# Hybrid decode step: late key tiles requested first, last dilated class before the importance product

## The chip, the cores and the metric

The kernel runs on one core of one Trainium2 chip. The metric is the device time of one execution in microseconds (us). TensorE multiplies matrices, VectorE, ScalarE and GpSimd do the work between products, and the sync engine (SyncE, "SPq" where its queue of instructions is meant) mostly asks for transfers from the chip's memory. Each engine takes its own instructions strictly in the order in which they are written; engines meet only at semaphores.

## The reference

One inference step of two layers for a prompt of 512 positions and a sample group of 8 sequences with 8 new positions each, on top of 2048 past positions. Each layer has two token mixers side by side, an output projection and an MLP. The change touches the sample group's mixers alone:

```python
# mixer A, sparse attention, for each of the 8 sequences
kvc = _compress(concat([gather(pool_cmp), kv_c]))       # paged rows -> 127 compressed tokens
p_cmp = softmax(q . kvc_k + alibi)
imp = sums of p_cmp over a query group and over each block's compressed tokens
top_i = top_k(imp + forced blocks, 16)                  # which blocks of 64 keys are read
o_sel = attention over the selected blocks;  o_win = attention over the last 512 keys
# mixer B, dilated attention, for each of the 8 sequences
for win, dil in ((128, 1), (512, 4), (2048, 16)):
    outs, lses += attention over every dil-th key of the last win
o_dil = outs combined by their softmax denominators
```

All data are fp32.

## The kernel before

The kernel handles a layer in stages: input projection, prompt attention, then a loop over the 8 sequences of the sample group (here called batches), then the output projection and the MLP of all rows together. The first seven batches of a layer run in a hardware loop (`Fori`), the last one is written out after it. Every engine has its own program with its own copy of this loop, and nothing but the written order and the semaphores sets what comes when.

A batch on TensorE is the function `batch` (from line 1228). It computes the dilated mixer's scores against 13 key tiles into one bank: tiles 0 to 4 come from `kda`, tiles 5 to 8 from `kdb`, and tiles 9 to 12, the late ones, are loaded over tiles 0 to 3 in `kda` as soon as these are used. `dilated_class(first)` issues 16 products for four tiles (line 1242). Its second call signals `kda_used`; its last call, for the late tiles, waits for the second landing in `kda` (`kda_ld`, line 1292) and signals `td_full`. Between them stand the compressed keys and values (lines 1266 and 1272), the compressed, window and new-key scores (lines 1279 to 1284), and the importance product (line 1290), which waits for `s_gs`, VectorE's scaling of the group sums. Behind them come the transposes of the compressed probabilities (line 1296), the scores of the selected branch (line 1302), transposes of probabilities (lines 1312 and 1320), the dilated outputs (line 1334), the window outputs (line 1343) and the transposes of the selected branch's probabilities (line 1353). At line 1360 TensorE waits for all 16 raw pages of the next batch and starts to compress them (line 1223); the selected branch's outputs (line 1369) and the batch's output (lines 1381 and 1386) stand within this compression, which ends the batch.

VectorE takes a batch in this order: compressed and window scores, group sums, new-key scores, then from the importance product the choice of blocks (lines 1842 to 1851), and after it the dilated scores, which wait for `td_full` (lines 1856 to 1858). ScalarE exponentiates each set of scores (line 733).

The sync engine's loop asks for transfers. `page_numbers` (line 484) reads the 16 physical page numbers of the next batch from an SBUF tile into registers, one after the other. `load_raw` (line 487) asks for the raw pages of the compressed branch by these numbers. `load_dilated_k_rest` (line 510) waits for `kda_used` and asks for the late tiles. `load_dilated_k` (lines 505 and 506) asks for the next batch's `kda` and `kdb`, after `td_full` has told that the late tiles are used. The window tiles (line 502) and the values (line 513) follow after the outputs that use the present ones, and the 16 selected pages (line 487 again) after `oa_full`, the end of the selected branch's outputs. The raw pages of the next batch overwrite the present ones, which is why they wait for `h_full`, the end of the present batch's compression. All these transfers are in one hardware queue.

Of the kernel before, what the change touches and what calls it, by code (L numbers as in the profile page):

```python
# [88 lines left out]
ND_TILES, ND_A = 13, 5  # L89
# [98 lines left out]
def build(nc, i, o):  # L188
    ctx = ExitStack()
    with ctx:  # L190
# [3 lines left out]
        def load_sem(name, per):  # L194
            return Count(ctx, nc, name, per, 16)

        def ev(name, per):
            return Count(ctx, nc, name, per)
# [151 lines left out]
        kda_ld, kdb_ld = load_sem("dilated_ka_loaded", 2), load_sem("dilated_kb_loaded", 1)  # L350
        vd_ld = load_sem("dilated_v_loaded", 1)
        td_full, td_used = ev("bank01_full", TD_N), ev("bank01_used", TD_N - 1)
# [64 lines left out]
        def _(sp):  # L417
# [10 lines left out]
            with sp.Fori(0, DEPTH) as l:  # L428
# [54 lines left out]
                def page_numbers(b):  # L483
                    return [sp.value_load(pages[0:1, ds(b * NPG + g, 1)], min_val=0, max_val=POOL - 1) for g in range(NPG)]  # L484

                def page_rows(page, g, cache, dst, sem):
                    sp.dma_start(dst[:, g, :], i[cache][L, ds(page, 1)].rearrange("o q p f -> (o q p) f")).then_inc(  # L487
                        sem.sem, 16)

                def of_batch(name, b):  # L490
                    return i[name][L, ds(b, 1)].rearrange("o q p g f -> (o q p) g f")

                def load_raw(page, groups):
                    for g in groups:
                        page_rows(page[g], g, "cache_kv_cmp", raw.rearrange("p (g f) -> p g f", g=NPG), raw_ld)
# [8 lines left out]
                def load_dilated_k(b):  # L504
                    sp.dma_start(kda, of_batch("dilated_k", b)[:, 0:ND_A, :]).then_inc(kda_ld.sem, 16)
                    sp.dma_start(kdb, of_batch("dilated_k", b)[:, ND_A:ND_A + 4, :]).then_inc(kdb_ld.sem, 16)

                def load_dilated_k_rest(b):
                    sp.wait_ge(kda_used.sem, kda_used.at(l * NB + b, 1))
                    sp.dma_start(kda[:, 0:4, :], of_batch("dilated_k", b)[:, ND_A + 4:, :]).then_inc(kda_ld.sem, 16)  # L510
# [8 lines left out]
                page = page_numbers(0)  # L519
# [12 lines left out]
                load_dilated_v(0)  # L532
                with sp.Fori(0, NB - 1) as b:
                    it = l * NB + b
                    page = page_numbers(b + 1)
                    sp.wait_ge(h_full.sem, h_full.at(it, 2))
                    sp.sem_inc(waits_taken_sp, 1)
                    load_raw(page, range(0, 2))
                    load_dilated_k_rest(b)
                    load_raw(page, range(2, 9))  # L540
                    sp.wait_ge(td_full.sem, td_full.at(it, TD_SD + 1))
                    load_dilated_k(b + 1)
                    load_raw(page, range(9, NPG))
                    sp.wait_ge(win_pv.sem, win_pv.at(it, 1))
                    sp.wait_ge(od_full.sem, od_full.at(it, 1))
                    load_window(b + 1)
                    load_dilated_v(b + 1)
                    sp.wait_ge(oa_full.sem, oa_full.at(it, 1))
                    sp.sem_inc(waits_taken_sp, 1)
                    load_selected(page)  # L550
# [363 lines left out]
        def _(pe):  # L914
# [3 lines left out]
            def rows_transposes():  # L918

                for t in range(NT):  # L920
                    R = ROWS[t]
                    pe.wait_ge(x_ld[t].sem, x_ld[t].at(0, 1))
                    for half in range(2):
                        if t >= 2:
                            pe.wait_ge(x_put.sem, x_put.at(0, 2 * (t - 2) + half + 1))
                            pe.sem_inc(waits_taken_pe, 1)
                        B = bank[2 * (t % 2) + half]
                        for j in range(4):
                            k = half * 4 + j
                            last = tr(B[:, j * P:j * P + R], x_rows[0:R, t, k * P:(k + 1) * P], ident[0:R, 0:R])  # L930
                        last.then_inc(x_tr.sem, 1)

            def norm_sums(r, odd, B):

                ones, S = const["all_ones"][:], B[:, 400:400 + NT]
                pe.wait_ge(sq_add.sem, sq_add.at(r, 3))
# [35 lines left out]
            def unit_operands(u):  # L972

                kind, c, j = UNITS[u]
                B = hT if kind == "out" else xT if kind == "up" else uT[c % 2]
                T = t_d if kind == "up" or kind == "down" and c == 3 else t_h
                return (lambda h, k: B[:, 4 * h + k, 0:HALF], lambda k: B[:, 4 + k, HALF:TOK], lambda q, k: T[:, q, k, :])

# [204 lines left out]
            with pe.Fori(0, DEPTH) as l:  # L1183
# [44 lines left out]
                def batch(it, more):  # L1228
# [17 lines left out]
                    def dilated_class(first):  # L1246

                        for p in range(4):
                            for g in range(4):
                                last = dilated_scores(first + g, p)  # L1250
                        return last
# [19 lines left out]
                    for k in range(2):  # L1271
# [12 lines left out]
                    mm(B[low, 64:128], q_a, kns[:], start=True, stop=True, skip_group_check=True).then_inc(  # L1284
                        sc_full.sem, 1)

                    B = bank[SC_BANK[SC_IMP]]
                    pe.wait_ge(s_gs.sem, s_gs.at(it, 1))
                    pe.sem_inc(waits_taken_pe, 1)
                    mm(B[:, 0:P], gs[:], s_c, start=True, stop=True).then_inc(sc_full.sem, 1)  # L1290

                    pe.wait_ge(kda_ld.sem, kda_ld.at(it, 2))
                    dilated_class(ND_A + 4).then_inc(td_full.sem, 1)
                    pe.wait_ge(td_used.sem, td_used.at(it, max(TD_PTC - 1, 0)))
                    pe.sem_inc(waits_taken_pe, 1)
                    tr(bank[TD_PTC % 2][:, 0:64], s_c, ident[0:64, 0:64]).then_inc(td_full.sem, 1)
# [99 lines left out]
                with pe.Fori(0, NB - 1) as b:  # L1396
                    batch(l * NB + b, True)
# [638 lines left out]
```

## Time and profile before

| what | us |
|---|---|
| median of 3 runs | 2606.39 |
| lowest and highest | 2605.32 and 2615.37 |
| the profiled execution | 2605.86 |
| its span in the trace | 2604.0 |
| TensorE busy | 2439.6 |
| VectorE busy | 1023.8 |
| ScalarE busy | 598.9 |
| GpSimd busy | 504.4 |
| the sixteen batches, both layers, from the timeline | some 676 |

The profile is of one execution. Its span runs from the first to the last recorded instruction; times in the rows are counted from its start. "Busy" of TensorE counts time in which some matmul was in flight. The share of busy time is a mean over stages: which wait ends last at one place of a batch can only be read there. An instruction that waits has the length of its idle time and its releaser in square brackets behind it.

### The profile page before, as it was taken

The numbers are of one execution on the slowest core, as the hardware profiler recorded it, in microseconds if no ns is written. First come the engines' busy times: TensorE is split into PE (matmuls) and PEld (weight loads), VectorE is DVE, ScalarE is ACT, GpSimd is POOL, SyncE is SP. The second block draws the span as 40 slices with busy tenths as digits, with TensorE's granted clock in tenths as the row PEclk, the third lists the DMA queues.
The fourth block names the chain that finished last, engine by engine and source line by source line (L and its number), as shares of the span: only waits on it lengthen the run. The fifth ranks groups of instructions, "written<-read, shape, count | busy, mean of one in ns | idle before, by whom it ended". The sixth has DMA issues, their size and how long they took to land.

```text
span 2604.0 us, 44719 instructions
## 1 busy us (share of the span) xinstructions
PE 2439.6 (94%) x13806; PEld 1755.9 (67%) x13806; DVE 1023.8 (39%) x3087; ACT 598.9 (23%) x1498; POOL 504.4 (19%) x511
## 2 busy tenths in 40 slices
PE   7998999898989999999999989998898989999998
PEld 4545767676666777777745457677666667777776
DVE  2002776434345322335510147753434442323374
ACT  2101564111112332221111025530111123222202
POOL 0001010000004344434200011000000233433340
PEclk9997999898999999999999989999898999999999
DMA  9622001776775354544365310047676743544541
GB/s 329 232 104 91 1 0 66 259 286 229 289 268 204 133 201 167 198 178 152 150 242 177 134 51 1 0 174 271 227 285 231 283 178 151 199 178 159 202 167 37
DMA packets 126229, 448.23 MB, mean 172 GB/s; under 512 B 17665, under 2 KB 89218, under 8 KB 104962
## 3 DMA queue, kind: packets, MB, share of 16 engines
q1 hardware_dynamic: 118768, 433.23, 45.2%
q10 hardware_dynamic: 7314, 13.20, 1.4%
q8 instruction: 72, 1.18, 0.2%
q14 instruction: 75, 0.61, 0.1%
HBM read 435.76 MB, written 152.57 MB: 226 GB/s over the span
## 4 chain that ended last, share of the span: by engine, by line
PE 77%; SPq 7%; issue 6%; DVE 5%; DMA 3%; ACT 1%; DVEq 0%; ACTq 0%; POOLq 0%
PE bank L963 35%; PE bank L1046 15%; PE bank L1126 5%; SPq L487 4%; SPq L484 4%; PE bank L1154 3%; DMA zone<-in_dilated_k 3%; PE bank L1223 3%; PE bank L1334 2%; PE bank L1139 2%; PE bank L1302 1%; PE bank L1242 1%; PE bank L1369 1%; PE bank L1149 1%; PE bank L944 1%
## 5 line engine op out<-in xcount | busy, mean ns | idle before, releaser
L963 PE MATMUL bank<-zone,ring 128*128 128x288 f32 x1664 | 424.8, 407 | 8.0 <-DVE zone L1512 5.4
L1046 PE MATMUL bank<-ring,hT 128*128 128x512 f32 (+3 forms) x960 | 395.5, 566 | 6.8 <-ACTq L701 5.0
L963 PEld LDWEIGHTS bank<-zone,ring 128*128 128x128 f32 x1664 | 314.8, 190 | 101.0 <-DVE zone L1512 10.9
L963 PE MATMUL bank<-zone,w 128*128 128x288 f32 x1408 | 353.5, 406 | 0.0
L963 PEld LDWEIGHTS bank<-zone,w 128*128 128x128 f32 x1408 | 267.5, 190 | 73.9
L1046 PEld LDWEIGHTS bank<-ring,hT 128*128 128x128 f32 (+1 forms) x960 | 169.4, 181 | 200.6 <-issue 186.4
L1223 PE MATMUL bank<-ring,w 128*128 128x128 f32 x2048 | 239.6, 277 | 0.0
L1223 PEld LDWEIGHTS bank<-ring,w 128*128 128x128 f32 x2048 | 232.1, 192 | 2.4 <-issue 2.4
L812 POOL TENSOR_TENSOR w<-ring 128x512 f32<-128x512 f32 x72 | 97.2, 1350 | 552.0 <-PE bank L963 311.0
L680 ACT ACTIVATE zone<-zone,stat 128x32 f32<-128x32 f32 (+4 forms) x256 | 128.4, 502 | 165.2 <-DVE stat L1658 163.3
L617 ACT COPY zone<-bank 128x288 f32<-128x288 f32 x72 | 28.7, 399 | 562.8 <-PE bank L963 534.7
L1126 PE MATMUL bank<-zone 128*128 128x512 f32 (+3 forms) x384 | 150.0, 474 | 0.2
L1154 PE MATMUL bank<-zone 128*128 128x128 f32 (+1 forms) x960 | 141.8, 279 | 0.4
L963 PE MATMUL bank<-xT,ring 128*128 128x288 f32 x512 | 135.3, 407 | 1.9 <-ACT zone L617 1.9
L883 POOL TENSOR_TENSOR zone<-constants,stat 128x1024 f32<-128x1024 f32 x16 | 30.3, 1896 | 513.2 <-DVE stat L1851 513.2
L1154 PEld LDWEIGHTS bank<-zone 128*128 128x128 f32 x960 | 123.1, 193 | 8.5 <-issue 7.0
L1242 PE MATMUL bank<-zone 128*32 128x128 f32 (+1 forms) x1664 | 77.9, 319 | 47.4 <-DMA zone<-in_dilated_k 47.4
L1658 DVE CUSTOM_DVE_ANT_0 zone<-bank,zone 128x32 f32<-128x32 f32 (+4 forms) x256 | 106.5, 416 | 36.6 <-PE bank L1126 22.8
L963 PEld LDWEIGHTS bank<-xT,ring 128*128 128x128 f32 x512 | 97.1, 191 | 29.6 <-ACT zone L617 2.9
L733 ACT ACTIVATE zone<-zone,stat 64x128 f32<-64x128 f32 (+1 forms) x64 | 48.6, 760 | 286.1 <-DVEq L1882 83.8
L815 POOL TENSOR_TENSOR w<-w,ring 128x512 f32<-128x512 f32 x72 | 109.7, 1523 | 13.5 <-POOL w L812 13.5
L609 ACT ACTIVATE ring<-ring,gains 128x256 f32<-128x256 f32 x256 | 105.3, 495 | 0.0
(240 smaller groups left out, 2926.9 us busy)
## 6 DMA issues: line engine op xcount, KB each, us to landing
out_dil_s<-in_state_kv_dil SPq DMA_DIRECT2D x48, 2720.0 KB, 11.9
ring<-in_w_units SPq DMA_DIRECT2D x72, 1024.0 KB, 4.8
zone<-in_dilated_v SPq DMA_DIRECT2D x16, 3328.0 KB, 11.2
ring<-in_cache_kv_cmp SPq DMA_DIRECT2D x256, 128.0 KB, 4.4
ring<-in_cache_kv_sel SPq DMA_DIRECT2D x256, 128.0 KB, 5.8
zone<-in_dilated_k SPq DMA_DIRECT2D x32, 1024.0 KB, 7.4
ring<-in_w_in SPq DMA_DIRECT2D x10, 2048.0 KB, 8.0
zone<-in_dilated_k SPq DMA_DIRECT2D x16, 1280.0 KB, 5.5
```

The lines of the kernel that those rows point to most:

```text
L484: return [sp.value_load(pages[0:1, ds(b * NPG + g, 1)], min_val=0, max_val=POOL - 1) for g in range(NPG)]
L487: sp.dma_start(dst[:, g, :], i[cache][L, ds(page, 1)].rearrange("o q p f -> (o q p) f")).then_inc(sem.sem, 16)
L609: last = nc.scalar.activation(w_[:, h, k], w_[:, h, k], ACT.Copy, scale=gain_of(l * 2 + 1, 4 * h + k))
L680: nc.scalar.activation(p_sb[:, m % 4, 0:w], p_sb[:, m % 4, 0:w], ACT.Exp, scale=-1.0, bias=stat[:, 16 + m % 4:17 + m % 4], accum_out=stat[ ...
L815: nc.gpsimd.tensor_tensor(c_[:, 1], c_[:, 0], w_[:, 0], ALU.subtract).then_inc(s_comb.sem, 1)
L963: last = mm(dst[:, 0:HALF], lhs[:, k, :], rhs(k), start=first and k == 0, stop=(k == 3), skip_group_check=True)
L1046: last = mm(dst, hT[:, k, t * P:t * P + ROWS[t]], ring[:, n % 2, k * CH:k * CH + width], start=start and k == 0, stop=stop and k == KT - 1)
L1126: mm(bank[m % 2][:, 0:w], q[:, m % 4 * P:(m % 4 + 1) * P], kT[:, 0:w], start=True, stop=True).then_inc(a_s.sem, 1)
L1154: last = mm(dst, p_pt[:, m % 2, c * P:(c + 1) * P], v, start=(c == 0), stop=(c == w // P - 1))
L1223: last = mm(out[:, k, first:first + P], w1[:, s, j, :], rawt[:, :, s, k, j % 8, :], start=(j == 0 and k == 0), stop=(j == 15 and k == 1), ...
L1242: return mm(S[32 * g:32 * g + M, e * P:(e + 1) * P], strips[:, a, at:at + M], tile[:, p * P:(p + 1) * P], start=(j == 0 and p == 0), stop= ...
L1658: V.tensor_tensor_reduce(p_sb[:, m % 4, 0:w], bank[m % 2][:, 0:w], bias, -1.0, BIG, ALU.add, ALU.min, stat[:, 16 + m % 4:17 + m % 4]).then ...
```

## The change

Two things. In the sync engine's loop the request for the late key tiles is moved from behind the second raw page to the top of the loop, ahead of the reading of the next batch's page numbers, and the raw pages 0 to 8 are then asked for in one go. On TensorE the last dilated class, with its wait for the late tiles, is moved ahead of the importance product. No transfer and no computation is added or removed. The call of `load_dilated_k_rest` behind the loop, for the last batch of a layer, stays; the order on TensorE changes in all 16 batches.

```diff
@@ sync engine, loop over batches
                     it = l * NB + b
+                    load_dilated_k_rest(b)
                     page = page_numbers(b + 1)
                     sp.wait_ge(h_full.sem, h_full.at(it, 2))
                     sp.sem_inc(waits_taken_sp, 1)
-                    load_raw(page, range(0, 2))
-                    load_dilated_k_rest(b)
-                    load_raw(page, range(2, 9))
+                    load_raw(page, range(0, 9))
                     sp.wait_ge(td_full.sem, td_full.at(it, TD_SD + 1))
                     load_dilated_k(b + 1)
                     load_raw(page, range(9, NPG))
@@ tensor engine, batch
+                    pe.wait_ge(kda_ld.sem, kda_ld.at(it, 2))
+                    dilated_class(ND_A + 4).then_inc(td_full.sem, 1)
                     B = bank[SC_BANK[SC_IMP]]
                     pe.wait_ge(s_gs.sem, s_gs.at(it, 1))
                     pe.sem_inc(waits_taken_pe, 1)
                     mm(B[:, 0:P], gs[:], s_c, start=True, stop=True).then_inc(sc_full.sem, 1)
 
-                    pe.wait_ge(kda_ld.sem, kda_ld.at(it, 2))
-                    dilated_class(ND_A + 4).then_inc(td_full.sem, 1)
                     pe.wait_ge(td_used.sem, td_used.at(it, max(TD_PTC - 1, 0)))
```

## Rows read from the trace of the kernel before

**Rows 1.** The page: busy time, share of the span and instructions of each engine
```profile
PE 2439.6 (94%) x13806; PEld 1755.9 (67%) x13806; DVE 1023.8 (39%) x3087; ACT 598.9 (23%) x1498; POOL 504.4 (19%) x511
```

**Rows 2.** The waits of the whole run: total us, times, longest us
```profile
PE bank L1242 <- DMA zone<-in_dilated_k: 47.4, 14, 5.1
```

**Rows 3.** TensorE in order of time, layer 0's fifth batch: start us, us, line, operation
```profile
635.03 2.94 PE L1242 MATMUL bank<-zone 128*128 128x128 f32 x72
...
646.44 1.94 PE L1242 MATMUL bank<-zone 128*32 128x128 f32 x32 [3.36 <-DMA zone<-in_dilated_k]
...
651.54 0.66 PE L1320 MATMUL bank<-c_ident,zone 128*128 128x128 f32 x4
...
661.15 1.58 PE L1223 MATMUL bank<-ring,w 128*128 128x128 f32 x12
...
679.32 2.94 PE L1242 MATMUL bank<-zone 128*128 128x128 f32 x72
```

**Rows 4.** The sync engine's transfer requests in the same batch
```profile
639.92 0.91 SPq L487 DMA_DIRECT2D ring<-in_cache_kv_cmp  x2
641.15 0.33 SPq L510 DMA_DIRECT2D zone<-in_dilated_k  x1
641.71 3.73 SPq L487 DMA_DIRECT2D ring<-in_cache_kv_cmp  x7
648.62 0.33 SPq L505 DMA_DIRECT2D zone<-in_dilated_k  x1
...
660.42 0.38 SPq L513 DMA_DIRECT2D zone<-in_dilated_v  x1
```

**Rows 5.** Line 484, page numbers, 620 to 650: ns min/median/max, first and last start
```profile
L484 SPq TENSOR_LOAD <-pages x16: 262/264/276, 629.3 to 639.0; - x16
L484 SPq SEQ_ASSERT  x16: 18/18/18, 629.8 to 639.5; - x16
```

**Rows 6.** Landings: the fifth batch's last raw page, then the last batch's late tiles
```profile
L487 SPq DMA_DIRECT2D ring<-in_cache_kv_cmp x1: 333/333/333, 653.1 to 653.1; - x1
DMA to landing us min/median/max: 6.3/6.3/6.3
...
DMA to landing us min/median/max: 5.3/5.3/5.3
```

**Rows 7.** Layer 0's last batch: TensorE, then the request for its late tiles
```profile
768.07 2.94 PE L1242 MATMUL bank<-zone 128*128 128x128 f32 x72
...
781.80 0.65 PE L1320 MATMUL bank<-c_ident,zone 128*128 128x128 f32 x4 [0.29 <-ACT zone L733]
...
770.34 0.33 SPq L510 DMA_DIRECT2D zone<-in_dilated_k  x1
```

**Rows 8.** TensorE: start of layer 0's first batch, of layer 1's first and last
```profile
457.67 2.94 PE L1242 MATMUL bank<-zone 128*128 128x128 f32 x72
...
1736.26 2.94 PE L1242 MATMUL bank<-zone 128*128 128x128 f32 x72
...
2048.20 2.94 PE L1242 MATMUL bank<-zone 128*128 128x128 f32 x72
```

**Rows 9.** VectorE in layer 0's last batch: first and last step of the chain
```profile
776.74 0.29 DVE L1842 TENSOR_REDUCE topk<-bank 128x32 f32<-128x128 f32 x1
...
780.72 0.15 DVE L1858 TENSOR_REDUCE stat<-sm 128x1 f32<-128x2 f32 x1
```

**Rows 10.** Busy time by stretch: us, PE, PEld, DVE, ACT, POOL, granted clock, DMA share, GB/s
```profile
643.10:646.50 3.40, 0.06 (x4) 0.07 (x8) 2.35 (x14) 0.86 (x2) 0.00 (x0) 0.50 0.98 377
646.50:649.90 3.40, 3.40 (x37) 2.03 (x39) 1.30 (x8) 0.02 (x1) 1.89 (x1) 0.50 0.64 189
854.70:858.10 3.40, 3.40 (x9) 2.37 (x8) 1.01 (x3) 0.00 (x0) 0.00 (x0) 0.50 0.00 0
```

**Rows 11.** TensorE: eight products of line 963, at half clock and elsewhere
```profile
854.33 3.87 PE L963 MATMUL bank<-hT,w 128*128 128x288 f32 x8 [2.43 <-DVE zone L1571]
...
902.22 2.21 PE L963 MATMUL bank<-xT,ring 128*128 128x288 f32 x8
```

## The prediction

> **What bounds the kernel now.** I read the page first: TensorE is busy 94% of the span [rows 1], so a change is worth what it takes off or puts on TensorE's own order of work. Then the list of who waited for whom over the whole run: TensorE stands 47.4 us, in 14 gaps, for the late key tiles [rows 2]. That is all that the change can aim at, 1.8% of the time. Then one batch in order of time, the fifth of layer 0, since the loop repeats it: it begins at 635.03, runs the importance product (line 1290), stands 3.36 us until the late class (line 1242) can start at 646.44, reaches the first products of the next batch's compression (line 1223) at 661.15, and the next batch begins at 679.32, after 44.29 us [rows 3]. Last, the sync engine in the same batch: it asks for the late tiles only at 641.15, two pages into its list [rows 4]. Those two pages are not why it is late. Before them stand 16 reads of page numbers, from 629.3 to 639.5 [rows 5], 10.2 us in which the engine does nothing else. They begin before the batch does, while nothing that the engine waits for has happened yet, so now they run under TensorE's compression of the batch before.
>
> **Moving the late tiles ahead.** The new first statement of the loop waits for `kda_used`. In the last batch of a layer, where the engine comes early, the transfer is asked for at 770.34, 2.27 us into the batch that began at 768.07 [rows 7], and lands 5.3 us later [rows 6]. So in all batches the tiles are there at 2.3 + 5.3 = 7.6 us, where in the fifth batch the class started 11.4 us in [rows 3]. This part does what it says.
>
> **What it puts behind that wait.** On the sync engine the wait holds back everything after it: the 16 page numbers, all 16 raw pages, the next batch's `kda` and `kdb`, the window tiles, the values. The page numbers can no longer run before the batch. Counted from the batch's start: request at 2.3, its issue 0.35, page numbers from about 2.9 to 13.1 (10.2 us, [rows 5]), first raw page 0.4 later as now (639.5 to 639.92, [rows 4, 5]) at 13.5. Nine raw pages at (3.73 - 0.33) / 6 = 0.57 us each [rows 4] make 5.1, so `kda` is asked for at 18.6, against 648.62 - 635.03 = 13.6 now. Its wait for the late class has been over since 9.5. From that request to the landing of the last raw page it is 653.1 + 6.3 - 648.6 = 10.8 us now [rows 4, 6]; the same transfers in the same order give 29.4, and I write 29.5 for the step to the matmul. Bounds: 29.2, if the register work goes 0.3 faster, and 30.6, if the last of the nine pages are still in flight when `kda` is asked for, which they were not in the fifth batch, where the engine stood between 645.4 and 648.62 [rows 4]. The Trainium skill (DMA: Bandwidth & Descriptors, Latency and other measured facts) gives a floor of some 600 ns for such a register load; the trace has 10.2 / 16 = 0.64 us for one with its register arithmetic, and by the page the landing would come 0.6 us earlier.
>
> **When TensorE gets there.** Its other terms improve a little. The order written out is now late class, then importance product. Class at 7.6, product at 9.5 instead of 7.6. VectorE takes its pick of blocks first and the dilated scores after it, in that order as before. In the last batch this chain runs from 776.74 to 780.87, 4.13 us [rows 9], then the exponentials, and the transposes of line 1320 follow 0.93 later at 781.80 [rows 7]. From a product at 9.5 the chain starts near 10.15 (0.65 for the product and the hand-over is my guess, 0.3 either way; only the last batches' term below rests on it) and the transposes near 15.2. In the fifth batch they now start at 16.5 [rows 3]. So of the 3.8 us by which the class comes earlier only 1.3 reach line 1320; the moved product gives the rest back, since it was ready earlier. From there to line 1223 it is 661.15 - 651.54 = 9.6 us, so TensorE stands before the compression at 24.8. The last raw page lands at 29.5. **The new wait is 4.7 us, and it sits in front of line 1223.** Now that page lands at 659.4 and is 1.7 us early [rows 3, 6]. Queued behind the waiting matmuls are the selected branch's output products, `oa_full`, with it the sync engine's 16 selected pages, and the rest of the compression.
>
> **The sum.** From line 1223 to the next batch's start is 679.32 - 661.15 = 18.17 us, all TensorE's own work [rows 3]. New period: 29.5 + 18.2 = 47.7. The seven looped batches of layer 0 take 768.07 - 457.67 = 310.4, those of layer 1 take 2048.20 - 1736.26 = 311.9 [rows 7, 8]; the mean is 44.45. That is +3.25 each, 14 of them: +45.5 us. It applies to the first batch of a layer too, whose page numbers were read before the loop and are now behind the wait as well.
>
> The last batch of each layer has no page numbers. Its transfer is asked for at the same time as now, so only the new order counts: the product waits for tiles that land at 7.6 and for the class's 1.9 us. The VectorE chain starts 1.0 to 1.5 us later than now, and line 1320 with it. Twice 1.2: +2.5 us.
>
> **The clock.** After the 3.4 us stand of the fifth batch the granted clock is 0.50, the 1.2 GHz level, from 643.1 to 649.9, though the matmuls had resumed at 646.44 [rows 3, 10]: a tail of 3.4 us. Now that tail covers the late class and the scores behind it, where little is lost. In the changed kernel a stand of 4.7 us comes in front of dense 128-column products. Eight dense matmuls of line 963 took 3.87 us where the clock was 0.50 and 2.21 elsewhere [rows 10, 11], a factor of 1.75, so a full tail of 3.4 us costs 3.4 x (1 - 1 / 1.75) = 1.46 us. I take 1.4, as a little of the tail falls on the narrower output products. Bounds: 0 if the clock holds, 2.3 if the tail is half as long again. 14 x 1.4: +20 us. The Trainium skill (TensorE: Matmul & The Clock Gate, Why this matters for your kernels) warns in the same sense that a stand of the engine between bursts puts the clock back to its lower level; it speaks against this change, and the trace agrees with its 0.50.
>
> Together 45.5 + 2.5 + 20 = 68 us on the profiled execution's own 2605.86, which lies 0.5 from the median of 2606.39: **2674 us, 2.6% slower.**
>
> **The rivals.** *The clock holds.* For it: the output products and transposes before the stand keep TensorE fully busy, where now the stand follows a thin stretch. Against it: 0.50 after the 3.4 us stand [rows 10]. Time: 2606 + 48 = 2654.
>
> *The values crowd the pages.* In the fifth batch the window tiles and the values (line 513, thirteen tiles) are asked for last, the values at 660.42, a microsecond after the last raw page had landed [rows 4, 6]. TensorE would release them some 1.3 us earlier in the batch, and the sync engine, which asks for the last raw page at 18.6 + 653.1 - 648.6 = 23.1, gets to them at 24: within a microsecond of that page, five before it lands. If they share the DMA engines, the page lands up to 3 us later; with 2 it is 14 x 2 = 28 more, 2702. The Trainium skill (DMA: Bandwidth & Descriptors, Two DMAs through the same engine are not ordered) leaves this open, and no row here shows these two side by side. Most of the pages' bytes are ahead in the queue, which speaks against it.
>
> *Faster: the pages are in time after all.* This needs one thing, that the last raw page lands before TensorE stands at line 1223 at 24.8. Then each looped batch gains the 1.3 us of line 1320, the two first batches less, some 18 us in all: 2588. It is decided by the page numbers: 4.7 us would have to come out of the 10.2, or out of the 10.8 of transfers. Nothing in [rows 4 to 6] leaves room for that. Landing at 26.3 would make it even, within 0.5%.
>
> **How the numbers follow.** Forecast 0.66; clock holds 0.14; values crowd 0.10; pages in time 0.05; landing near 26.3, no difference 0.05. The likeliest case's own range is 14 x (2.9 + 0.9) + 2 = 55 to 14 x (4.1 + 2.0) + 3 = 88, so 2661 to 2694. To leave out no more than 2 in 10 it must reach down past the held clock, and halfway up to the crowded pages: 2645 to 2698. About 0.5%, 13 us, is what a measurement of this kernel can tell from no change. Faster 0.05, the same 0.05, slower 0.90.
>
> **What would show it.** Right: a wait of TensorE at line 1223 for a page of `in_cache_kv_cmp`, 14 times, 4 to 5 us each, where none is listed now; the late tiles requested 2.3 us into each batch and the class at about 7.6; page numbers from 2.9 to 13.1; a period of some 49 us; granted clock 0.50 just after 29.5. The wait for the late tiles falls to about 1.5 us each, between line 1283 and the class, and there are short new ones at lines 1312 and 1320 for VectorE and ScalarE. Wrong: if the reads of page numbers come before the request, or if the last raw page lands less than 27 us after the start, the sum falls. If the clock is 1.00 behind the stand, the 20 us fall alone.

## The result and the profile after

| | before | after |
|---|---|---|
| median, us | 2610.88 (4 runs) | 2694.31 (4 runs) |
| profiled execution, us | 2605.86 | 2693.23 |
| its span, us | 2604.0 | 2691.4 |
| TensorE busy, us | 2439.6 | 2479.4 |
| the 14 looped batches, us | 622.3 | 706.5 |

The changed kernel takes 1.0316 times the time of the one before (95% interval 1.0271 to 1.0361). Of the 87.4 us between the two profiled executions 84.2 lie in the looped batches: the seven of layer 0 now take 355.7 us and the seven of layer 1 take 350.9.

The waits of the whole run after the change (total us, times, longest). The 47.4 us of [rows 2] have become 23.7 in 16 gaps, and two large entries are new:

```profile
PE bank L1222 <- DMA ring<-in_cache_kv_cmp: 56.7, 14, 5.0
PE bank L1311 <- DVE stat L1857: 38.2, 16, 2.5
PE bank L1241 <- DMA zone<-in_dilated_k: 23.7, 16, 3.6
```

Most line numbers from here on are one lower than before: line 1222 is the compression, 1241 the dilated classes, 1301 the selected scores, 1311 and 1319 the transposes of probabilities, 1368 the selected branch's outputs. In the experiments they shift with each edit; the text names the role.

TensorE in layer 0's fifth batch after the change, which answers to [rows 3]:

```profile
655.73 2.94 PE L1241 MATMUL bank<-zone 128*128 128x128 f32 x72
...
662.82 1.08 PE L1241 MATMUL bank<-zone 128*32 128x128 f32 x32 [1.03 <-DMA zone<-in_dilated_k]
663.84 0.48 PE L1291 MATMUL bank<-zone,gs 64*128 64x128 f32 x2
...
664.35 1.95 PE L1301 MATMUL bank<-ring,q_s 128*64 128x512 f32 x8
668.82 0.49 PE L1311 MATMUL bank<-c_ident,zone 64*128 64x64 f32 x5 [2.52 <-DVE stat L1857]
669.59 0.67 PE L1319 MATMUL bank<-c_ident,zone 128*128 128x128 f32 x4 [0.29 <-ACT zone L732]
...
685.38 2.93 PE L1222 MATMUL bank<-ring,w 128*128 128x128 f32 x12 [3.37 <-DMA ring<-in_cache_kv_cmp]
688.24 3.08 PE L1368 MATMUL bank<-ring,zone 128*64 128x128 f32 x32
...
706.01 1.28 PE L1241 MATMUL bank<-zone 128*128 128x128 f32 x9
```

The class starts 7.1 us into the batch, where it stood until 11.4, and line 1319 starts 13.9 in instead of 16.5. None of it arrives at the end. The compression starts 29.65 us in instead of 26.1, and its first twelve products take 2.93 us instead of 1.58. The sync engine in the same batch, which answers to [rows 4 and 5]:

```profile
658.07 0.33 SPq L510 DMA_DIRECT2D zone<-in_dilated_k  x1
669.24 4.87 SPq L487 DMA_DIRECT2D ring<-in_cache_kv_cmp  x9
674.45 0.33 SPq L505 DMA_DIRECT2D zone<-in_dilated_k  x1
...
680.71 0.33 SPq L502 DMA_DIRECT2D zone<-in_window_tiles  x1
```

```profile
L484 SPq TENSOR_LOAD <-pages x16: 263/268/276, 658.6 to 668.3; - x16
```

The page numbers stand between the request for the late tiles and the first raw page, 658.6 to 668.8. In [rows 5] the same 10.2 us began six microseconds before the batch; now they begin 2.9 us after its start. The granted clock behind the stand (columns as in [rows 10]):

```profile
683.70:687.10 3.40, 1.72 (x8) 1.72 (x9) 0.00 (x0) 0.00 (x0) 0.00 (x0) 0.51 1.17 460
687.10:690.50 3.40, 3.40 (x28) 3.17 (x29) 0.00 (x0) 0.00 (x0) 0.00 (x0) 0.50 0.97 415
690.50:693.90 3.40, 3.40 (x36) 3.06 (x33) 0.35 (x1) 0.00 (x0) 0.00 (x0) 0.99 0.91 361
```

It is at 0.50, the 1.2 GHz level, until 690.5, five microseconds after TensorE resumed at 685.38. It had been there once before in the same batch, behind the stand of 2.52 us ahead of line 1311, where the first ten dilated outputs (line 1333) take 3.91 us:

```profile
669.90:673.30 3.40, 2.56 (x10) 0.72 (x11) 2.46 (x10) 0.00 (x0) 0.62 (x4) 0.53 0.71 201
673.30:676.70 3.40, 3.40 (x18) 0.79 (x14) 0.16 (x1) 0.77 (x1) 0.00 (x0) 0.50 0.83 228
```

### The profile page after: what moved, and what is told of

It is laid out like the page before. It is cut to its first block, busy times and chain, and to the rows that moved or that the text cites. A ratio compares the mean times of both kernels' runs of the same rounds, so it can differ in the third digit from the quotient of the medians.

```text
span 2691.4 us, 44719 instructions
## 1 busy us (share of the span) xinstructions
PE 2479.4 (92%) x13806; PEld 1781.0 (66%) x13806; DVE 1022.2 (38%) x3087; ACT 598.9 (22%) x1498; POOL 503.3 (19%) x511
## 4 chain that ended last, share of the span: by engine, by line
PE 64%; SPq 9%; issue 5%; DVE 4%; DMA 4%; ACT 1%; DVEq 0%; ACTq 0%; POOLq 0%
PE bank L962 34%; PE bank L1222 9%; PE bank L1045 7%; SPq L484 4%; SPq L487 4%; DMA ring<-in_cache_kv_cmp 3%; PE bank L1125 3%; PE bank L1153 2%; PE bank L1368 2%; PE bank L1138 1%; PE bank L1241 1%; PE bank L1148 1%; PE bank L943 1%; PE bank L1380 0%; DVE zone L1657 0%
## 5 line engine op out<-in xcount | busy, mean ns | idle before, releaser
L1222 PE MATMUL bank<-ring,w 128*128 128x128 f32 x2048 | 257.1, 289 | 56.7 <-DMA ring<-in_cache_kv_cmp 56.7
L1222 PEld LDWEIGHTS bank<-ring,w 128*128 128x128 f32 x2048 | 247.9, 202 | 60.3 <-DMA ring<-in_cache_kv_cmp 57.9
L616 ACT COPY zone<-bank 128x288 f32<-128x288 f32 x72 | 28.6, 397 | 565.5 <-PE bank L962 537.4
L1657 DVE CUSTOM_DVE_ANT_0 zone<-bank,zone 128x32 f32<-128x32 f32 (+4 forms) x256 | 106.5, 416 | 36.6 <-PE bank L1125 22.8
L814 POOL TENSOR_TENSOR w<-w,ring 128x512 f32<-128x512 f32 x72 | 109.5, 1521 | 13.5 <-POOL w L811 13.5
L1333 PE MATMUL bank<-zone 128*16 128x512 f32 (+2 forms) x416 | 90.3, 769 | 13.4 <-DVE zone L1867 13.4
## 6 DMA issues: line engine op xcount, KB each, us to landing
zone<-in_dilated_v SPq DMA_DIRECT2D x16, 3328.0 KB, 14.4
```

What stands on the lines that cost most here:

```text
L814: nc.gpsimd.tensor_tensor(c_[:, 1], c_[:, 0], w_[:, 0], ALU.subtract).then_inc(s_comb.sem, 1)
L1222: last = mm(out[:, k, first:first + P], w1[:, s, j, :], rawt[:, :, s, k, j % 8, :], start=(j == 0 and k == 0), stop=(j == 15 and k == 1), ...
L1657: V.tensor_tensor_reduce(p_sb[:, m % 4, 0:w], bank[m % 2][:, 0:w], bias, -1.0, BIG, ALU.add, ALU.min, stat[:, 16 + m % 4:17 + m % 4]).then ...
```

## The experiments

Three explanations were to be told apart. The first is that of the prediction: page numbers behind the wait make the raw pages late, and the clock falls for the stand. The second: the new order on TensorE costs. The third: the transfers, not the numbers, are what is late, or slow the stretch behind. The table gives each kernel's median, its ratio to the kernel before from the same chip, and means over the 14 looped batches of its profiled execution, counted from a batch's start (the last two columns are a duration and a sum; all times in us).

| kernel | median | ratio (95%) | late class starts | transposes, line 1320 | last raw page | compression starts | from there to next batch | sum of 14 |
|---|---|---|---|---|---|---|---|---|
| before | 2611 | 1 | 11.4 | 16.7 | 24.4 | 26.3 | 18.2 | 622 |
| changed | 2694.3 | 1.0316 (1.027 to 1.036) | 7.5 | 14.4 | 29.9 | 29.95 | 20.5 | 706.5 |
| sync part | 2699.8 | 1.0323 (1.028 to 1.036) | 8.05 | 14.0 | 30.1 | 30.1 | 20.6 | 710 |
| TensorE part | 2678.6 | 1.0248 (1.020 to 1.030) | 11.3 | 19.1 | 24.0 | 30.7 | 18.2 | 684 |
| stand filled | 2672.3 | 1.0211 (1.017 to 1.026) | 7.6 | 14.5 | 30.15 | 30.6 | 18.15 | 682 |
| numbers split | 2624.5 | 1.0041 (1.002 to 1.006) | 7.6 | 14.4 | 26.3 | 26.5 | 18.2 | 626 |
| numbers first | 2595.0 | 0.9929 (0.990 to 0.995) | 9.85 | 15.8 | 22.8 | 25.4 | 18.2 | 610 |
| ScalarE, old order | 2619.4 | 1.0035 (1.001 to 1.006) | 8.2 | 14.15 | 22.0 | 25.6 | 18.2 | 613 |
| ScalarE, new order | 2645.8 | 1.0137 (1.011 to 1.017) | 7.6 | 14.6 | 21.7 | 26.6 | 18.2 | 627 |
| ScalarE, old order, filled | 2608.8 | 0.9989 (0.997 to 1.001) | 8.3 | 14.9 | 22.1 | 24.5 | 18.2 | 597 |
| ScalarE in the loop only | 2602.6 | 0.9959 (0.994 to 0.998) | 8.3 | 14.2 | 22.15 | 25.9 | 18.2 | 616 |
| the same, filled | 2576.7 | 0.9858 (0.983 to 0.989) | 8.3 | 14.4 | 22.1 | 24.0 | 18.2 | 590 |
| TensorE part, filled | 2661.5 | 1.0189 (1.016 to 1.022) | 11.5 | 18.2 | 23.7 | 29.9 | 18.2 | 673 |

### The sync engine's part alone

```diff
+                    load_dilated_k_rest(b)
                     page = page_numbers(b + 1)
...
-                    load_raw(page, range(0, 2))
-                    load_dilated_k_rest(b)
-                    load_raw(page, range(2, 9))
+                    load_raw(page, range(0, 9))
```

> The sync engine's part alone: the late tiles requested first in the loop, TensorE's order as before (importance product, then late class). Theory (the page numbers, held behind the wait, bring the last raw page at about 29.9 us into the batch, and the clock falls behind the stand): nothing of the loss depends on the order on TensorE, since it waits for the page anyway. Stand at the compression about 14 x 4.5 us, line 1320 near 13.8, period about 50.4, time within 8 us of the changed kernel's 2694. Rival (the moved product and class cost a good part of the 87 us): the time falls to 2660 or below.

Measured: 2699.8 us, the same as the whole change. The sync engine's part explains the loss by itself; next to it, the order on TensorE adds nothing that can be measured, because TensorE stands for the raw pages either way.

### TensorE's part alone

The second half of the change's diff, with the sync engine as before.

> TensorE's part alone: late class ahead of the importance product, the sync engine's order as before. The tiles still land near 11.4 us into a batch, so the product now waits for them. Theory: VectorE's choice of blocks starts at about 13.5 instead of 8.8 and line 1320 at about 18.5 instead of 16.6, so the loop's batches lose about 2 us each and the time is 2625 to 2645; no stand at the compression. Rival (the order is neutral, as VectorE would be late anyway): within 5 us of the kernel before.

Measured: 2678.6 us, a miss: 67 us, twice the upper end of what was expected. The two parts do not add up, as each hides under the other's wait. The fifth batch shows where the excess comes from:

```profile
666.62 1.93 PE L1242 MATMUL bank<-zone 128*32 128x128 f32 x32 [5.24 <-DMA zone<-in_dilated_k]
668.48 0.79 PE L1292 MATMUL bank<-zone,gs 64*128 64x128 f32 x2
...
674.48 0.65 PE L1320 MATMUL bank<-c_ident,zone 128*128 128x128 f32 x4 [0.29 <-ACT zone L733]
675.97 3.25 PE L1334 MATMUL bank<-zone 128*128 128x512 f32 x10 [0.84 <-DVE zone L1868]
```

The late class starts 11.3 us in, as expected, and most of line 1320's delay was expected too (19.1 us in, expected 18.5). What was not counted: the first ten dilated outputs behind it take 3.25 us instead of the 2.11 of the kernel before, and from line 1320 to the compression it is 11.6 us on average instead of 9.6. The clock fell a second time:

```profile
663.00:673.00 10.00, 6.37 (x43) 2.75 (x43) 3.58 (x19) 0.86 (x2) 0.56 (x1) 0.50 0.82 293
673.20:676.60 3.40, 1.77 (x11) 1.04 (x11) 1.90 (x10) 0.76 (x2) 2.21 (x8) 0.99 0.96 396
676.60:680.00 3.40, 3.40 (x16) 0.78 (x18) 1.61 (x7) 0.00 (x0) 0.00 (x0) 0.51 0.65 221
```

### The stand of the changed kernel filled with products

```diff
                     if more:
+                        for _ in range(17):
+                            mm(bank[HID_BANK[0]][:, 0:P], w1[:, 0, 0, :], w1[:, 0, 1, :], start=True, stop=True,
+                               skip_group_check=True)
                         pe.wait_ge(raw_ld.sem, raw_ld.at(it + 1, NPG))
```

> The changed kernel with 17 extra 128 x 128 fp32 products in front of TensorE's wait for the raw pages (3.9 us at full clock, results overwritten by the compression; the outputs do not depend on them). They fill the stand and leave the landing where it is. Theory (the 2.35 us per batch that the stretch from the compression to the next batch grew are the lower clock): granted clock 1.00 behind the stand, that stretch back to 18.2 from 20.5 us, 14 x 2.3 = 33 us less, minus some 2 us each in the two first batches where TensorE comes late: 2660 to 2668. Rival (the stretch grew because transfers of values and pages run beside it): it stays at 20.5 and the time at 2694 or a little over.

Measured: 2672.3 us, 22 less than the changed kernel, with 17 products more in 14 batches; 26 to 34 less were expected. The raw pages land 0.2 us later than there, at 30.15 us. The fifth batch:

```profile
686.21 4.04 PE L1360 MATMUL bank<-w 128*128 128x128 f32 x34
690.63 1.60 PE L1222 MATMUL bank<-ring,w 128*128 128x128 f32 x12 [0.38 <-DMA ring<-in_cache_kv_cmp]
692.17 1.97 PE L1371 MATMUL bank<-ring,zone 128*64 128x128 f32 x32
```

```profile
690.60:694.00 3.40, 3.37 (x44) 3.14 (x44) 0.00 (x0) 0.00 (x0) 0.00 (x0) 1.00 1.02 436
```

The granted clock behind the stand is 1.00, the twelve products take 1.60 us instead of 2.93, the outputs 1.97 instead of 3.08, and the stretch to the next batch is back at 18.15 us. The transfers beside it are as dense as before (436 GB/s), so they are not what stretched it. The clock's share of the loss is 14 x (20.51 - 18.15) = 33 us. The kernel does not win all of it: in the first batch of each layer TensorE comes late to the extra products, and the compression starts at 34.2 and 32.1.

### The page numbers split

Against the changed kernel; `page_numbers` gets a second argument, the pages whose numbers it reads.

```diff
-                    page = page_numbers(b + 1)
+                    page = page_numbers(b + 1, range(0, 9))
...
                     load_dilated_k(b + 1)
+                    page.update(page_numbers(b + 1, range(9, NPG)))
```

> The changed kernel with the reads of page numbers split: nine before the first nine raw pages, seven after the requests for kda and kdb. Half of the suspected cost leaves the chain ahead of kda. Theory: kda requested at 14.3 instead of 18.7, the last raw page at the same 23.3 but with nothing big in front of it, landing at 25.6 to 26.5; TensorE stands 0.5 to 1.2 us or not at all, so the clock holds, period 44.0 to 45, time 2600 to 2615. Rival (the pages are late because of the transfers themselves, not the numbers): landing stays over 29, time 2690.

Measured: 2624.5 us. Seven reads of a register fewer ahead of `kda` take 70 of the 83 us away, with the late tiles still requested first and TensorE's new order kept. The clock's share goes with the stand: from the compression to the next batch it is 18.2 us again. In the fifth batch:

```profile
638.47 0.33 SPq L510 DMA_DIRECT2D zone<-in_dilated_k  x1
645.16 4.95 SPq L487 DMA_DIRECT2D ring<-in_cache_kv_cmp  x9
650.46 0.33 SPq L505 DMA_DIRECT2D zone<-in_dilated_k  x1
650.98 0.33 SPq L506 DMA_DIRECT2D zone<-in_dilated_k  x1
656.08 3.78 SPq L487 DMA_DIRECT2D ring<-in_cache_kv_cmp  x7
```

`kda` goes out 14.3 us into the batch that began at 636.13, instead of 18.7. The last raw page is requested as late as in the changed kernel but has nothing big in front of it, and lands at 26.3. The median is 9 us over the range expected; the batches' sum of 626 fits the period expected (44.0 to 45), and the rest lies outside them and is not explained.

### The numbers first, then the request

```diff
                     page = page_numbers(b + 1)
+                    load_dilated_k_rest(b)
                     sp.wait_ge(h_full.sem, h_full.at(it, 2))
                     sp.sem_inc(waits_taken_sp, 1)
-                    load_raw(page, range(0, 2))
-                    load_dilated_k_rest(b)
-                    load_raw(page, range(2, 9))
+                    load_raw(page, range(0, 9))
```

> The sync engine reads all 16 page numbers first, then asks for the late tiles, then for the raw pages 0 to 8; TensorE's order as before. Only the two raw pages and the 1.2 us in front of the tiles go, the numbers stay under TensorE's compression of the batch before. Theory: request at 4.6 us into the batch instead of 6.1, class at 9.8, line 1320 near 15, kda requested about 12.5 so the pages land near 23, no stand at the compression, period about 43: 2580 to 2592. Rival (the moved request itself disturbs the pages): a stand at the compression, 2620 or more.

Measured: 2595.0 us, 0.7% faster than the kernel before, 3 us over the upper edge of what was expected. The request moves past two raw pages only and keeps the numbers under the compression. The looped batches take 12.5 us less.

### The request given to ScalarE

```diff
@@ sync engine
                     page = page_numbers(b + 1)
...
-                    load_raw(page, range(0, 2))
-                    load_dilated_k_rest(b)
-                    load_raw(page, range(2, 9))
+                    load_raw(page, range(0, 9))
...
-                load_dilated_k_rest(NB - 1)
...
@@ scalar engine
-                def batch(it):
+                def batch(it, b):
+                    act.wait_ge(kda_used.sem, kda_used.at(it, 1))
+                    act.dma_start(kda[:, 0:4, :], i["dilated_k"][ds(l, 1), ds(b, 1)].rearrange(
+                        "o q p g f -> (o q) p g f")[:, ND_A + 4:, :]).then_inc(kda_ld.sem, 16)
```

> The late tiles are requested by ScalarE, which is idle when kda_used comes, and not by the sync engine at all; its page numbers run under the compression as in the kernel before. TensorE's order as before. This gives the early landing without what the changed kernel pays for it. Theory: landing at 7.3, class at 8.0, line 1320 at 13.9, raw pages landing near 21, no stand at the compression. TensorE reaches it at 23.6 where the clock holds and up to 26.3 where it falls for the stand at line 1312, as in the sync part alone. Period 42 to 44, time 2570 to 2595. Rival (early tiles bring nothing, VectorE being the bound): within 8 us of the kernel before.

Measured: 2619.4 us, a miss: slower than before, though in 12 looped batches the tiles land at 7.3 and the raw pages at 21.3 to 22.5, as expected. The looped batches win 9 us. The two last batches lose more: in them line 1320 starts 22.7 and 24.4 us after their start instead of 13.7. Layer 0's last batch began at 758.71; the sync engine's requests, ScalarE's, and TensorE's wait in it:

```profile
759.11 0.33 SPq L559 DMA_DIRECT2D ring<-in_w_units  x1
759.72 0.65 SPq L447 DMA_DIRECT2D out_dil_s<-in_state_kv_dil  x1
760.62 0.35 SPq L559 DMA_DIRECT2D ring<-in_w_units  x1
```

```profile
760.99 0.34 ACTq L729 DMA_DIRECT2D zone<-in_dilated_k  x1
```

```profile
776.52 1.93 PE L1243 MATMUL bank<-zone 128*32 128x128 f32 x32 [9.75 <-DMA zone<-in_dilated_k]
```

In the kernel before, the sync engine's wait for `kda_used` also held back the first two weight units of the output projection and a 2.7 MB copy, 4.7 MB together. Without it they go out 1.9 to 0.4 us before the late tiles, which then land 15.5 us after their request instead of 5.3.

With TensorE's new order on top:

> As the run before (request by ScalarE), with TensorE's order as in the changed kernel: late class ahead of the importance product. The tiles land at 7.2 and the class takes 1.0 us, so the product comes at 8.2 instead of 7.6 while VectorE is busy with the new keys' scores until 8.7. Theory: line 1320 at the same 13.9, time within 6 us of the run before. Rival (the new order costs by itself, as the TensorE part alone lost 67 us): 20 us or more over the run before.

Measured: 2645.8 us, 26 over the old order: a miss. In the ordinary batches the expectation holds: they take 0.4 us more on average. It fails where the tiles come late: in the first batch of each layer they land at 9.4, the product waits for them, and the period is 47.9 us instead of 43.5; in the last batches line 1320 starts at 26.3 instead of 23.5. Of the 28.6 us between the two profiled executions 13.5 lie in the looped batches and 5.6 ahead of line 1320 in the last ones; the rest is not explained. So the order on TensorE is nearly neutral where the tiles land before VectorE has finished the new keys' scores, and costs where they land later.

With 8 products ahead of line 1312's wait, old order (they write bank 7, which the dilated outputs overwrite):

```diff
+                    for _ in range(8):
+                        mm(bank[7][:, 0:P], const["other_half"][:], const["both_halves"][:], start=True, stop=True,
+                           skip_group_check=True)
                     pe.wait_ge(s_exp.sem, s_exp.at(it, EX_WIN))
```

> The request by ScalarE with the old order, and 8 extra 128 x 128 fp32 products (1.8 us at full clock, results overwritten; the outputs do not depend on them) in TensorE's stand of 2.5 us ahead of line 1312. Theory (the stand there makes the clock fall in the stretch behind it, which costs TensorE 1.5 to 2.7 us before the compression): granted clock stays 1.00 between 14 and 21 us into a batch, TensorE reaches the compression at 23.5 in every batch, period 41.7, some 10 to 20 us less than without the extra products. Rival (that stretch is bound by VectorE and ScalarE, the clock there costs nothing): the same time or a little more.

Measured: 2608.8 us, 10.6 less. The looped batches take 597 us instead of 613: nine of them run in 41.7 us with no fall of the clock at all. Where TensorE does not stand for VectorE at this place, the extra products cost: the first batch of each layer takes 46.0 us instead of 43.5, and line 1320 of the last batches starts at 27.1 and 26.4 instead of 22.7 and 24.4 (up to 1.4 of it because the tiles come later).

### The request by ScalarE in the loop only

Against the kernel with ScalarE throughout:

```diff
@@ scalar engine
-                    act.wait_ge(kda_used.sem, kda_used.at(it, 1))
-                    act.dma_start(kda[:, 0:4, :], i["dilated_k"][ds(l, 1), ds(b, 1)].rearrange(
+                    if b is not None:
+                        act.wait_ge(kda_used.sem, kda_used.at(it, 1))
+                        act.dma_start(kda[:, 0:4, :], i["dilated_k"][ds(l, 1), ds(b, 1)].rearrange(
...
-                batch(l * NB + NB - 1, NB - 1)
+                batch(l * NB + NB - 1, None)
@@ sync engine, behind its loop
+                load_dilated_k_rest(NB - 1)
```

> ScalarE requests the late tiles in the loop's batches; in the last batch of a layer the sync engine does it, as in the kernel before. TensorE's order as before. The runs with ScalarE in all batches landed the tiles of the last batch at 17.8 us, since the sync engine no longer waited there and put two weight units and 2.7 MB of state copy ahead of them. Theory: that cost 9 to 12 us twice and nothing else did; the last batches land at 7.3 again, and the time falls by 18 to 24 us against the run with ScalarE throughout, to 0.990 to 0.997 of the kernel before. Rival (ScalarE's queue is slower for it in itself): no change in the ratio, 1.0035.

Measured: 2602.6 us, 16.8 less than with ScalarE throughout; the last batches' tiles land at 7.1 again. The size was overrated by a few us; the cause of the late landing, the requests in front of it, is shown. Of the 3 us by which the class starts earlier little is left, 0.4%, and the clock says why. In the fifth batch line 1323 (the transposes of line 1320) starts 13.9 us in, then:

```profile
651.51 0.49 PE L1315 MATMUL bank<-c_ident,zone 64*128 64x64 f32 x5 [1.96 <-DVE stat L1861]
652.28 1.11 PE L1323 MATMUL bank<-c_ident,zone 128*128 128x128 f32 x4 [0.29 <-ACT zone L736]
654.23 3.92 PE L1337 MATMUL bank<-zone 128*128 128x512 f32 x10 [0.84 <-DVE zone L1871]
```

```profile
652.00:655.40 3.40, 2.28 (x6) 1.17 (x6) 2.05 (x9) 0.16 (x2) 1.21 (x8) 0.55 0.98 408
655.40:658.80 3.40, 3.40 (x16) 0.77 (x18) 0.96 (x6) 0.00 (x0) 0.00 (x0) 0.50 1.02 368
```

The first ten dilated outputs take 3.92 us, where the kernel before and the kernel below need 2.11. The stand moved from the late tiles to the wait for VectorE's scores, and the fall of the clock moved with it, from a stretch where TensorE had little to do into one where it is the bound.

### The same with two stands filled

```diff
+                    for _ in range(5):
+                        mm(bank[7][:, 0:P], const["other_half"][:], const["both_halves"][:], start=True, stop=True,
+                           skip_group_check=True)
                     B = bank[SC_BANK[SC_IMP]]
                     pe.wait_ge(s_gs.sem, s_gs.at(it, 1))
...
+                    for _ in range(8):
+                        mm(bank[7][:, 0:P], const["other_half"][:], const["both_halves"][:], start=True, stop=True,
+                           skip_group_check=True)
                     pe.wait_ge(s_exp.sem, s_exp.at(it, EX_WIN))
```

> The run before with extra 128 x 128 fp32 products in two stands of TensorE: 5 ahead of the importance product (1.15 us at full clock in a stand of 1.5), 8 ahead of line 1312 (1.8 in 2.5); results overwritten, the outputs do not depend on them. Theory (the clock falls for these stands and costs up to 2.7 us before the compression): period 41.7 in nearly all loop batches, the two first ones 46, ratio 0.983 to 0.990. Rival (the extra products delay what they stand in front of as much as they save): the ratio of the run before.

Measured: 2576.7 us, 1.4% faster than the kernel before and the fastest of all. The fifth batch, and the whole batch's clock:

```profile
644.31 2.05 PE L1313 MATMUL bank<-constants 128*128 128x128 f32 x16
646.33 0.49 PE L1321 MATMUL bank<-c_ident,zone 64*128 64x64 f32 x5
647.11 0.65 PE L1329 MATMUL bank<-c_ident,zone 128*128 128x128 f32 x4 [0.29 <-ACT zone L736]
648.60 2.11 PE L1343 MATMUL bank<-zone 128*128 128x512 f32 x10 [0.84 <-DVE zone L1877]
```

```profile
633.25:674.88 41.63, 40.28 (x403) 31.77 (x402) 17.25 (x57) 4.94 (x11) 3.11 (x9) 1.00 0.77 277
```

Twelve of the fourteen batches take 41.6 to 41.7 us at a clock of 1.00 throughout. Thirteen products a batch that compute nothing take 26 us off the kernel.

### TensorE's part alone, filled

```diff
+                    for _ in range(20 if more else 0):
+                        mm(bank[7][:, 0:P], const["other_half"][:], const["both_halves"][:], start=True, stop=True,
+                           skip_group_check=True)
                     pe.wait_ge(kda_ld.sem, kda_ld.at(it, 2))
```

> TensorE's part alone (late class first, sync engine as before) with 20 extra 128 x 128 fp32 products (4.6 us at full clock) ahead of its wait for the late tiles, in the loop's batches. TensorE's part alone lost 67 us where 15 to 35 were expected. Theory (25 to 35 of them are the order itself, the product and VectorE's choice waiting for the tiles; the rest is the lower clock, which reached the late class and the dilated outputs): class in 1.1 us instead of 1.9, from line 1320 to the compression 9.7 us instead of 11.2 to 12.4, time 2635 to 2650. Rival (all of it is the order): no change, 2678.

Measured: 2661.5 us, 17 less than without them; 28 to 43 were expected. The class takes 1.08 us as expected and line 1320 comes 0.9 earlier. But the stand ahead of line 1312 grows from 0.71 us in the fifth batch to 2.50, the dilated outputs behind it take 3.70 us, and from line 1320 to the compression it is still 11.7 us. The second fall of the clock, which was there without the filling too, stays when only the first stand is filled.

## Why the prediction was right, point by point

**The late tiles.** Requested 2.3 us into every batch, as predicted. The class starts at 7.1 to 7.4 us instead of 7.6, but at 9.6 and 9.25 in the first batch of each layer, where other loads are still under way, and at 7.9 in layer 0's last.

**The chain behind the wait.** Page numbers from 2.9 to 13.1 (predicted 2.9 to 13.1), `kda` at 18.7 (18.6), last raw page at 29.9 on average (29.4). This was the term that mattered, and it came out as 14 x (29.95 - 26.29) = 51 us, against 45.5. The missing half microsecond is in the requests, which go out at 23.2 to 24.7 where 23.1 was counted. The row of one read itself is 0.26 us, but 16 with their register arithmetic took 10.2 us in both kernels, 0.64 each. With this spacing the Trainium skill's floor of some 600 ns for a register load (DMA: Bandwidth & Descriptors, Latency and other measured facts) agrees. The split of the numbers is the direct proof: 4.4 us fewer of them ahead of `kda` brought the compression 3.45 us forward. The last page is asked for at the same 23.6 in both and lands 6.3 us later in one and 2.7 in the other, so it is through `kda` and `kdb` ahead of it in the queue that the numbers make it late, as the prediction's chain has it.

**Class, then product.** Here a step failed, without harm to the sum. I had read 1.94 us for the late class in the fifth batch and put the product at 9.5. That row stood at a clock of 0.50 [rows 10]; at full clock the class takes 1.08, the product comes at 8.2, and VectorE is only just ready for it. So line 1320 came at 14.4 on average (13.9 in ordinary batches), not 15.2. A second step failed the other way. The 9.6 us from line 1320 to the compression were taken over from the kernel before, but the wait ahead of line 1311, forecast as short, is 38.2 us in 16 gaps, up to 2.5 each, and the clock falls behind it: in the fifth batch it is 0.50 and the first ten dilated outputs take 3.91 us, not 2.11. TensorE stands before the compression at 25.9 on average (29.95 less 56.7 / 14), not at 24.8, and the new wait is 4.05 us, not 4.7. Neither error reached the sum, which goes by the page's landing and not by TensorE's arrival; but the arrival of 24.8, by which the faster side was weighed, was a microsecond too early. In the last batches the faster class made the loss 1.0 us together instead of 2.5. Another 2.2 us of the difference lie outside the batches and are not explained.

**The clock.** The mechanism was right and the term too small: 14 x (20.51 - 18.17) = 33 us instead of 20. In eleven batches the clock stays low for some 4.5 to 6 us behind the stand, where the single row I took it from had 3.4; in two more it is some 3 us, and in layer 1's first batch it does not fall (18.2 us to the next batch). The twelve products of the compression are slowed by 2.93 / 1.58 = 1.85, not by 1.75, and the selected branch's outputs are slowed as well (3.08 us against 1.97), which I had half left out. The mean of 2.34 us a batch is what I had set as the bound, 2.3 for "the tail half as long again". The filled stand shows that all of it is the clock. The Trainium skill's rule (TensorE: Matmul & The Clock Gate, Why this matters for your kernels), that stands between bursts bring the lower clock back, was on the right side, and the trace agrees with 0.50 behind the stand at the compression. Shorter stands had the same behind them: 2.52 us in the changed kernel (0.53, then 0.50) and 1.96 us with the request by ScalarE in the loop only (0.55, then 0.50).

**The sum.** 51.3 + 32.9 + 1.0 + 2.2 = 87.4 us, against 45.5 + 20 + 2.5 = 68. The measured 2694 is in the range of 2645 to 2698, near its top, and on the side that was forecast. Both large terms came out too small, the landing by 6 us and the clock by 13. The likeliest case's own range, 2661 to 2694, is just reached; its upper end counts 4.1 us a batch for the landing, where the stated bound gives 30.6 + 18.17 - 44.45 = 4.3.

**The rivals.** The clock did not hold. The values do not crowd the pages: they are requested at 681.1, two microseconds after the last raw page at 679.0 and four before it lands, and that page lands as fast as before, 6.4 us after its request (6.3 in [rows 6]):

```profile
L487 SPq DMA_DIRECT2D ring<-in_cache_kv_cmp x1: 332/332/332, 679.0 to 679.0; - x1
...
DMA to landing us min/median/max: 6.4/6.4/6.4
```

The faster side was decided where I had put it, by the page numbers. Where they stay in front of the wait, the same idea gains 0.7% (16 us); where the request in the loop goes to another engine, 0.4%, and with filled stands 1.4%. My estimate of 18 us for it was of the right size.

## What to carry to other kernels

Before a wait is moved to the top of an engine's loop, list everything queued behind it, register reads and later loops' transfers too: here 10.2 us of reads that cost nothing while they ran ahead of the wait became a third of the 29.9 us after which the last page lands, and, the other way round, taking the same wait off the sync engine let 4.7 MB pass in front of what mattered. A row that follows a stand may be a row at half clock; read the clock beside a duration before it is used where the clock will be another. And a stand taken from a place where TensorE had little to do is no gain if the next stand puts the lower clock on dense work.

## What the runs showed of the hardware

The late class of 16 products of 32 columns by 128 took 1.08 us at a clock of 1.00 and 1.93 to 1.94 at 0.50; twelve records of 128 x 128 took 1.58 and 2.93.

Products that compute nothing paid in stands of TensorE of 1.5 to 5 us: 17 a batch in one stand of the changed kernel took 22 us off, 13 in two stands of the version with the request by ScalarE in the loop only 26 us.

A transfer requested by ScalarE landed in some 5 us when the sync engine's queue was quiet and in 15.5 to 17 us with 4.7 MB asked for on that queue 0.4 to 2 us earlier. This agrees with the Trainium skill (DMA: Bandwidth & Descriptors, Issuing engines are not separate DMA queues), which says that all issuing engines share the DMA engines and that another issuer saves only the sequencer's time, usually a small thing. In this loop the sequencer's time was not small: the 10.2 us of register reads made the raw pages late, and the stand that followed brought the fall of the clock.
